# Gathering the rows of two experts at once from split rows in a mixture-of-experts trunk kernel

**Profiler page.** How to read it: one execution, slowest core, us unless ns; L and a number is a source line. 1 busy time by engine, 2 the same in 40 slices (tenths; PEclk the granted TensorE clock), 3 DMA queues, 4 the chain that set the end, 5 groups by cost and what they waited for, 6 DMA issues and landing times.

```text
span 1518.8 us, 19670 instructions
## 1 busy us (share of the span) xinstructions
PE 1480.0 (97%) x6889; PEld 1225.9 (81%) x6889; DVE 1205.2 (79%) x983; ACT 1009.0 (66%) x917; POOL 13.3 (1%) x25
## 2 busy tenths in 40 slices
PE   7989999999989999999999999999999999999996
PEld 6877888877877888888888888888888888888875
DVE  5876555457877888888888898898888889889884
ACT  6656434456656677777777677777777777777774
POOL 3000000000000000000000000000000000000000
PEclk9999999999989999999999999999999999999998
DMA  9514656554514899999999999999999999999980
GB/s 341 204 56 139 203 184 193 187 172 145 190 56 166 281 367 374 337 357 379 338 346 374 345 357 369 349 356 360 383 339 358 376 341 351 371 342 358 362 304 28
DMA packets 198647, 434.29 MB, mean 286 GB/s; under 512 B 7570, under 2 KB 32344, under 8 KB 198616
## 3 DMA queue, kind: packets, MB, share of 16 engines
q1 hardware_dynamic: 197224, 431.13, 79.6%
q0 software_dynamic: 1248, 2.69, 0.5%
q10 hardware_dynamic: 144, 0.07, 0.0%
HBM read 432.80 MB, written 1.05 MB: 286 GB/s over the span
## 4 chain that ended last, share of the span: by engine, by line
PE 94%; DVE 3%; ACT 2%; issue 0%; DMA 0%; SPq 0%; DVEq 0%; ACTq 0%
PE ps L319 29%; PE ps L321 29%; PE ps L320 29%; PE ps L1363 3%; PE ps L1713 2%; PE ps L1494 1%; ACT w_hi L304 0%; PE ps L1729 0%; PE ps L1727 0%; DVE w_lo L310 0%; PE ps L1499 0%; DMA h<-x_d 0%; DVE yc L875 0%; DVE x_lo L859 0%; ACT xb_hi L509 0%
## 5 line engine op out<-in xcount | busy, mean ns | idle before, releaser
L310 DVE TENSOR_TENSOR w_lo<-raw,w_hi 128x2048 fp32r<-128x2048 f32 (+1 forms) x411 | 933.8, 2280 | 208.5 <-ACT w_hi L304 207.2
L304 ACT ACTIVATE w_hi<-raw 128x2048 fp32r<-128x2048 f32 (+1 forms) x411 | 784.4, 1910 | 300.6 <-PE ps L321 299.2
L319 PE MATMUL ps<-w_hi,x_hi 128*128 128x512 f32 (+1 forms) x1184 | 471.4, 398 | 10.0 <-DVE w_lo L310 3.4
L321 PE MATMUL ps<-w_hi,x_lo 128*128 128x512 f32 (+1 forms) x1184 | 463.5, 391 | 0.0
L320 PE MATMUL ps<-w_lo,x_hi 128*128 128x512 f32 (+1 forms) x1184 | 463.2, 391 | 0.0
L319 PEld LDWEIGHTS ps<-w_hi,x_hi 128*128 128x128 f32 x1184 | 226.1, 191 | 56.4 <-issue 7.0
L321 PEld LDWEIGHTS ps<-w_hi,x_lo 128*128 128x128 f32 x1184 | 225.7, 191 | 47.3
L320 PEld LDWEIGHTS ps<-w_lo,x_hi 128*128 128x128 f32 x1184 | 225.8, 191 | 43.5
L319 PE MATMUL ps<-w_hi,ff_hi 128*128 128x512 f32 x528 | 206.2, 391 | 1.4 <-DVE ff_lo L1147 1.4
L321 PE MATMUL ps<-w_hi,ff_lo 128*128 128x512 f32 x528 | 205.6, 389 | 0.0
L320 PE MATMUL ps<-w_lo,ff_hi 128*128 128x512 f32 x528 | 205.4, 389 | 0.0
(11 more groups left out here) (238 smaller groups left out, 833.9 us busy)
## 6 DMA issues: line engine op xcount, KB each, us to landing
raw<-moe_w_gu_d SPq DMA_DIRECT2D x224, 1024.0 KB, 5.3
raw<-moe_w_down_d SPq DMA_DIRECT2D x112, 1024.0 KB, 5.6
raw<-ffn_w_gu_d SPq DMA_DIRECT2D x44, 512.0 KB, 4.5
raw<-w_in_d SPq DMA_DIRECT2D x20, 1024.0 KB, 5.1
raw<-ffn_w_down_d SPq DMA_DIRECT2D x10, 1024.0 KB, 4.9
raw<-w_out_d SPq DMA_DIRECT2D x8, 1024.0 KB, 5.4
raw<-ple_w_gate_d SPq DMA_DIRECT2D x8, 1024.0 KB, 6.5
raw<-w_in_d SPq DMA_DIRECT2D x4, 544.0 KB, 9.2
```

The lines of the kernel that those rows point to most:

```text
L304: nc.scalar.activation(w_hi[:, c % SPLIT, 0:w], raw[:, c % RING, 0:w], ACT.Copy).then_inc(hi_ready, 1)
L310: nc.vector.tensor_tensor(w_lo[:, c % SPLIT, 0:w], raw[:, c % RING, 0:w], w_hi[:, c % SPLIT, 0:w].bitcast(F32), ALU.subtract).then_inc(lo_ ...
L319: nc.tensor.matmul(acc, xh, wh, start=start, stop=False)
L321: return nc.tensor.matmul(acc, xl, wh, start=False, stop=stop)
```

**Timings so far.**

| quantity | value |
|---|---|
| time, median of 3 runs | 1516.26 us (1516.2 to 1520.89) |
| the profiled execution | 1520.58 us, span 1518.8 us |
| TensorE matmul busy, share of span | 1480.0 us, 97% |
| VectorE busy, ScalarE busy | 1205.2 us (79%), 1009.0 us (66%) |
| expert stage, 489 to 1477 us: TensorE, VectorE, ScalarE busy | 987.00, 868.01, 718.65 us |
| expert stage: granted clock, DMA share, rate | 1.00, 0.97, 353 GB/s |
| 491.0 to 494.4 us (first gather): granted clock, DMA share | 0.66, 0.00 |
| ScalarE rounding of a 128x2048 weight tile (mean) | 1910 ns |
| VectorE subtraction for a 128x2048 weight tile (mean) | 2280 ns |
| waits of 560 to 1480 us: ScalarE's rounding for TensorE | 197.7 us in 253 waits |
| waits of 560 to 1480 us: VectorE's subtraction for ScalarE | 106.6 us in 180 waits |

**Task.**

```python
def moe_swiglu(h, router_w, w_gu, w_down):
    ...
    logits = (xf @ router_w).astype(jnp.float32)
    top_val, top_idx = lax.top_k(logits, TOP_K)
    gates = jax.nn.softmax(top_val, axis=-1)
    ...
    xs = xf[row_tok].reshape(nb, EXPERT_BLOCK, d)

    def expert_block(args):
        xb, e = args
        return swiglu(xb, w_gu[e], w_down[e])

    ys = lax.map(expert_block, (xs, block_e)).reshape(m_rows, d)
    out = jnp.zeros((t, d), jnp.float32).at[row_tok].add(ys.astype(jnp.float32) * row_w[:, None])
    return out.astype(h.dtype).reshape(bsz, seq, d)
```

**Modification.**

`pick` holds the columns of two experts side by side (256 columns, fp32r). The gather runs once for each pair of experts. It multiplies `pick` with the high parts `rows_hi0` and `rows_hi1` and the low parts `rows_lo` of the normed rows, all fp32r, in place of the float32 rows. ScalarE and VectorE make these parts once, ahead of the first gather. In PSUM a gathered half takes two banks, so that in the loop the gather is done in two halves through banks 6 and 7: the first before the down products of the sixth block of the odd expert, the second after them, once the low part of the first half has been taken out. Each half is split by one instruction of 128x1024 on ScalarE and one on VectorE. `x_hi` and `x_lo` hold both experts' rows, and `gate_up` takes the half of its expert. The results' parts `y_hi` and `y_lo` move to another place. The loop over experts is one over pairs, with the last pair behind it. ScalarE's copy to `pickT` comes before the sixth block's first split, for even experts too.

```diff
@@ -146,7 +147,9 @@
         p_lo = sb("p_lo", [2, SEQ], F32R)
         zeros = sb("zeros", [512], F32R)
         with (nc.sbuf_tensor("z_front", [P, C_DV], F32), nc.sbuf_tensor("xb_lo0", [P, 4, SEQ], F32R) as xb_lo0,
-              nc.sbuf_tensor("z_mid", [P, D_IN - 4 * SEQ + Z_PAD], F32), nc.sbuf_tensor("xb_lo1", [P, 4, SEQ], F32R) as xb_lo1):
+              nc.sbuf_tensor("z_mid", [P, PICK_AT - C_DV - 4 * SEQ], F32), nc.sbuf_tensor("pick", [P, TT, 2 * P], F32R) as pick,
+              nc.sbuf_tensor("z_rest", [P, D_IN + C_DV + Z_PAD - PICK_AT - 4 * P], F32),
+              nc.sbuf_tensor("xb_lo1", [P, 4, SEQ], F32R) as xb_lo1):
             pass
         z = sb("z", [TT, D_IN])
         sb("z_end", [Z_END])
@@ -196,13 +203,12 @@
 
         silu_g, ff = z[:, 0, 0:512], z[:, 1, 0:512]
         g_row = z[:, 0, 512:512 + D]
-        pick = z[:, 1, 512:768].rearrange("p (t n) -> p t n", t=TT)
...
-        xe_hi, xe_lo = (a[:, 0:4, :].rearrange("p k (m n) -> p (k m) n", m=2) for a in (x_hi, x_lo))
-        y_hi, y_lo = (a[:, 4:8, :].rearrange("p k n -> p (k n)") for a in (x_hi, x_lo))
+        rows_lo = xb_hi[:, :, :].rearrange("p k n -> p (k n)").rearrange("p (t n) -> p t n", t=TT)
+        y_hi, y_lo = (a[:, :, :].rearrange("p k n -> p (k n)") for a in (xb_lo0, xb_lo1))
         end_hi, end_lo = (a[:, :, :].rearrange("p j n -> p (j n)") for a in (p_hi, p_lo))
         ps = ctx.enter_context(nc.psum_tensor("ps", [P, 8, 512], F32))
 
@@ -732,6 +739,9 @@
 
             act.wait_ge(logitT_ready, 1)
             nc.scalar.activation(gzT[0:2 * N_EXP, :], ps[0:2 * N_EXP, 4, 0:SEQ], ACT.Copy).then_inc(logitT_copied, 1)
+            for t, rows_hi in enumerate((rows_hi0, rows_hi1)):
+                act.wait_ge(xg_ready, t + 1)
+                nc.scalar.activation(rows_hi[:, :], xn[:, t, :], ACT.Copy).then_inc(rows_hi_ready, 1)
             act.wait_ge(chosen_ready, 2)
             nc.scalar.activation(e_gate[:, :, 1:1 + N_EXP], e_gate[:, :, 1:1 + N_EXP], ACT.Exp).then_inc(lexp_ready, 1)
             split_hi(act, T_UP[1] + 3)
@@ -739,12 +749,12 @@
             act.wait_ge(again_ready, 1)
             again = act.value_load(again_t[0:1, 0:1], min_val=0, max_val=1)
 
-            def expert_rows_hi(n):
-
-                for half in range(2):
-                    act.wait_ge(m_gathered, n * 2 + (half + 1))
-                    nc.scalar.activation(xe_hi[:, 4 * half:4 * half + 4, :],
-                                         ps[:, 6 + half, :].rearrange("p (k n) -> p k n", k=4), ACT.Copy).then_inc(m_xhi, 1)
+            def expert_rows_hi(pair, half, bank=6):
+
+                act.wait_ge(m_gathered, pair * 2 + (half + 1))
+                nc.scalar.activation(x_hi[:, 4 * half:4 * half + 4, :],
+                                     ps[:, bank:bank + 2, :].rearrange("p b (k n) -> p (b k) n", k=2), ACT.Copy
+                                     ).then_inc(m_xhi, 1)
 
             def expert_out_hi(half):
                 nc.scalar.activation(y_hi[:, 512 * half:512 * half + 512], ps[:, 4 + half, :],
@@ -778,40 +788,57 @@
                 for c in range(8, 12):
                     split_hi(act, T_MOE + c, g)
 
-            def gather_block(n, g, more):
-
+            def scatter_rows(n):
+                act.wait_ge(m_pickT, n + 1)
+                nc.scalar.activation(pickT[:, :], ps[:, 3, 0:SEQ], ACT.Copy).then_inc(m_pickT_copied, 1)
+
+            def even_expert(n, g0):
+                first_block(n, g0)
+                with act.Fori(1, N_MB - 2) as j:
+                    plain_block(g0 + j)
+                scatter_rows(n)
+                with act.Fori(N_MB - 2, N_MB) as j:
+                    plain_block(g0 + j)
+
+            def odd_expert(n, g0, pair=None):
+
+                first_block(n, g0)
+                with act.Fori(1, N_MB - 2) as j:
+                    plain_block(g0 + j)
+                scatter_rows(n)
+                g = g0 + (N_MB - 2)
                 split_hi(act, T_MOE + 6, g)
                 upper_T(g + 1)
-                act.wait_ge(m_pickT, n + 1)
-                nc.scalar.activation(pickT[:, :], ps[:, 3, 0:SEQ], ACT.Copy).then_inc(m_pickT_copied, 1)
                 split_hi(act, T_MOE + 7, g)
                 gate_of(T_MOE + 5, g)
                 for c in range(8, 11):
                     split_hi(act, T_MOE + c, g)
-                if more:
-                    expert_rows_hi(n + 1)
-                else:
+                if pair is None:
                     upper_T(g + 2, end_hi)
+                    split_hi(act, T_MOE + 11, g)
+                    return
+                expert_rows_hi(pair, 0)
                 split_hi(act, T_MOE + 11, g)
-
...
+            with act.Fori(0, again * (N_EXP // 2) + (N_EXP // 2 - 1)) as pair:
+                even_expert(pair * 2, pair * (2 * N_MB))
+                odd_expert(pair * 2 + 1, pair * (2 * N_MB) + N_MB, pair + 1)
+            even_expert(again * N_EXP + (N_EXP - 2), again * (N_EXP * N_MB) + (N_EXP - 2) * N_MB)
+            odd_expert(again * N_EXP + (N_EXP - 1), again * (N_EXP * N_MB) + (N_EXP - 1) * N_MB)
             g_end = again * (N_EXP * N_MB) + N_EXP * N_MB
             split_hi(act, T_MOE + 0, g_end)
             act.wait_ge(m_half, 1)
@@ -1217,19 +1244,19 @@
             for free in (m_act, m_lo):
                 dve.sem_inc(free, 1)
 
-            def picks(n):
+            def picks(pair):
 
                 for t in range(TT):
-                    nc.vector.tensor_scalar(pick[:, t, :], cst[:, K_IOTA:K_IOTA + P], slot_of[:, t, bass.ds(n, 1)], None,
-                                            ALU.is_equal).then_inc(m_pick, 1)
-
-            def expert_rows_lo(n):
-                for half in range(2):
-                    dve.wait_ge(m_xhi, n * 2 + (half + 1))
-                    nc.vector.tensor_tensor(xe_lo[:, 4 * half:4 * half + 4, :],
-                                            ps[:, 6 + half, :].rearrange("p (k n) -> p k n", k=4),
-                                            xe_hi[:, 4 * half:4 * half + 4, :].bitcast(F32),
-                                            ALU.subtract).then_inc(m_xlo, 1)
+                    for i in range(2):
+                        nc.vector.tensor_scalar(pick[:, t, i * P:(i + 1) * P], cst[:, K_IOTA:K_IOTA + P],
+                                                slot_of[:, t, bass.ds(pair * 2 + i, 1)], None,
+                                                ALU.is_equal).then_inc(m_pick, 1)
+
+            def expert_rows_lo(pair, half, bank=6):
+                dve.wait_ge(m_xhi, pair * 2 + (half + 1))
+                nc.vector.tensor_tensor(x_lo[:, 4 * half:4 * half + 4, :],
+                                        ps[:, bank:bank + 2, :].rearrange("p b (k n) -> p (b k) n", k=2),
+                                        x_hi[:, 4 * half:4 * half + 4, :].bitcast(F32), ALU.subtract).then_inc(m_xlo, 1)
 
             def expert_out_lo(n):
                 for half in range(2):
@@ -1247,6 +1274,10 @@
                     op1=ALU.add).then_inc(m_added, 1)
 
             picks(0)
+            for t, rows_hi in enumerate((rows_hi0, rows_hi1)):
+                dve.wait_ge(rows_hi_ready, t + 1)
+                nc.vector.tensor_tensor(rows_lo[:, t, :], xn[:, t, :], rows_hi[:, :].bitcast(F32),
+                                        ALU.subtract).then_inc(rows_lo_ready, 1)
 
             eg, eg2 = e_gate[:, :, 1:1 + N_EXP], e_gate[:, :, 1 + N_EXP:]
             link(nc.vector.tensor_reduce(top, logit[:, :, :], AX.X, ALU.max))
@@ -1295,42 +1327,52 @@
                 mult(g + 2, T_MOE + 7, g)
                 split_lo(dve, T_MOE + 11, g)
 
-            def gather_block(n, g, more):
-
+            def even_expert(n, g0):
+                first_block(n, g0)
+                with dve.Fori(1, N_MB) as j:
+                    plain_block(g0 + j)
+
+            def odd_expert(n, g0, pair=None):
+
+                first_block(n, g0)
+                with dve.Fori(1, N_MB - 2) as j:
+                    plain_block(g0 + j)
+                g = g0 + (N_MB - 2)
                 split_lo(dve, T_MOE + 6, g)
                 lower_T(g + 1)
-                if more:
+                if pair is not None:
                     dve.wait_ge(m_pickT, n + 1)
-                    picks(n + 1)
+                    picks(pair)
                 for c in range(7, 10):
                     split_lo(dve, T_MOE + c, g)
-                if more:
-                    split_lo(dve, T_MOE + 10, g)
-                    mult(g + 2, T_MOE + 7, g)
-                    expert_rows_lo(n + 1)
-                else:
+                if pair is None:
                     mult(g + 2, T_MOE + 7, g)
                     split_lo(dve, T_MOE + 10, g)
                     lower_T(g + 2, end_hi, end_lo)
+                    split_lo(dve, T_MOE + 11, g)
+                    return
+                split_lo(dve, T_MOE + 10, g)
+                mult(g + 2, T_MOE + 7, g)
+                expert_rows_lo(pair, 0)
+                split_lo(dve, T_MOE + 11, g)
```

(148 more changed lines are left out.)

**Outcome.** New time over old: 0.9943, so faster.

The changed kernel takes 1508.77 us (median of 5 runs, 1507.05 to 1511.32) against 1518.52 us for the kernel before (median of 5 runs, 1516.2 to 1520.89). The ratio is 0.9943 with a 95% interval of 0.9932 to 0.9954, so it is 8.7 us faster (7.0 to 10.3 us).

A forecast was written before the change was run, and what follows sets the result against it. The prediction took TensorE to bound the expert stage, busy 987.0 of 988 us. Its terms, 9.5 + 3.5 - 4.5 = 8.5 us faster, gave 1508 us, with a range of 1503 to 1515.

The forecast's parts named there:

- The price of a new matmul: Gather: a 256-column fp32r matmul costs about 0.118 us, scaled from 272 columns at 0.125, so 3.8 us per pair.
- No new wait in the loop: Loop gathers: the second half's low part is ready about 1 us before it is needed, so nothing charged.
- The first gather loses: Ahead of the first expert matmul: 4 us lost, perhaps 1 us more at the lower clock; 4.5 us in the sum.
- ScalarE's late start: First gather: VectorE's row subtractions and two more picks delay ScalarE's exponential, so its split and copy slip about 3 us.
- the wider split of the gathered rows `x`: First gather: the x split, now twice as wide, adds 1 us before the first expert matmul.
- The clock term: First gather: perhaps 1 us more lost at the lower clock (0.66) seen there.
- the loop: Expert loop: three pairs save 9.5 us, and the second expert's gather, moved into the first, saves 3.5 more.
- The counter-case: Expert stage: VectorE waits hold TensorE 4 to 5 us per pair, DMA lacks reserve; 1520 us; slower given 0.05.

**Why the prediction was right.**

The forecast was 1508 us, 8.5 us faster; measured were 1508.77 us and a ratio of 0.9943 (0.9932 to 0.9954), 8.7 us faster.

**The main cause** is TensorE time of the gather, the matmuls that bring an expert's rows together. In the expert stage TensorE is busy 987 of 988 us, so what is taken from it comes off the end as long as no other wait takes its place. A float32 gather for one expert held it 3.48 us, so two held it 6.96 us; the gather for two experts from split rows holds it 3.78 us. The period of two experts fell from 246.23 to 242.95 us, three times in the loop, and the second expert's gather went out of the loop, 3.48 us. Together that is 13.3 us, and the stretch from the first to the last block's multiplication of gate and up fell from 961.8 to 948.4 us, 13.4 us.

**It needs both parts of the change.** Gathering two experts at once from the float32 rows, with the moved buffers and wider splits of the change kept, took 6.71 us of TensorE for a pair and 1514.34 us in all (ratio 0.9979), with the expert stage 0.8 us shorter than before. Split rows with matmuls of 128 columns took 7.04 us for a pair, a period of 246.25 us, and 1525.52 us in all (ratio 1.0054); of what it lost against the changed kernel, 9.7 us lie between the first and the last multiplication and 7.2 us at the first gather. A float32 matmul costs by its columns, 0.218 us at 128 and about 0.42 us at 256. An fp32r matmul with a 128-wide weight load costs 0.110 us at 128 columns and 0.118 us at 256, so only there is the second half of the columns nearly free.
The Trainium skill, "FP8 and Floating Point Precision", section "TensorE Precision Notes", says that true FP32 takes four passes through the array. By that rule, 4 x 128 columns at 2.4 GHz are an estimated 0.213 us, and the trace agrees with its 0.218 us. The Trainium skill, "TensorE: Matmul & The Clock Gate", section "LDWEIGHTS (loading the stationary operand)", puts a weight load at the number of its columns over 1.2 GHz, by estimate 0.107 us for 128. The 0.110 us from one 128-column matmul to the next is near it, while the profile's own record of such a weight load lasts 0.19 us and overlaps the next one; that the weight load is what sets the 0.110 us was not tried by itself.

**The price of a new matmul** was taken from 272-column matmuls (0.125 us) and scaled to 0.118 us, 3.8 us for a pair. Measured were 0.118 us and 3.78 us. This step held.

**No new wait in the loop** was charged, since the second half of the gathered rows would have its low part ready about 1 us early. Measured: it is ready 0.71 us before the first matmul that reads it. The low part of the first half, for which the second gather half waits, is ready 1.17 us early. So the step held, with little to spare. With three quarters of the loop's gather left out, TensorE waited 0.56 us for the one and 0.20 us for the other, and the stretch from the first to the last multiplication got only 6.1 us shorter for 8.5 us of matmuls.

**The first gather loses** was right in kind and 1.1 us too large. Forecast were 3 us from ScalarE's late start, 1 us from the wider split of the gathered rows `x`, and part of 1 us for the clock, 4.5 us in all. From VectorE's first pick (its first instruction for the pick matrix) to the first expert matmul the time grew from 6.18 to 9.52 us, 3.3 us. ScalarE's weight split started 0.93 us after the first pick before and 3.59 us after it now, a slip of 2.7 us. From the start of the split of `x` to the first matmul it took 1.70 us and takes 2.37, 0.7 us more. The clock term was the one that did not come: the stretch from the first pick to the first multiplication grew by 3.4 us, no more than the two slips, so the low clock (0.66 from 491.0 to 494.4 us before, 0.67 from 484 to 489 us after) cost nothing further. Moving VectorE's part of the logits ahead of the row subtractions took 1.2 us off the 9.52, which shows that ScalarE's late start was a cause; the split of `x` then waited 0.98 us for the gather, so that the gather's end sets the rest.

**That the totals agree so closely is in part luck.** The expert stage gained 10.0 us where 8.5 were forecast, since the loop gave 13.4 for 13.0 and the first gather took 3.4 for 4.5. The ratio of the runs says 8.7 us (7.0 to 10.3), which allows for both numbers, and what makes up the 1.3 us between 10.0 and 8.7 is open. The 1508 us were counted from a median of 1516.26 us; in the runs beside the changed kernel the kernel before had 1518.52. The counter-case, in which VectorE or DMA gives the gain back at 1520 us, did not come. With 8.5 us more of gather left out, the kernel went on to 1499.81 us, at a DMA share that had been 0.97 before the change and was 0.98 after it; only the short waits for VectorE appeared.

**What to carry to other kernels.**

When a small matmul is repeated with a fresh weight load each time, look at the distance between starts for its width and its data type: here fp32r at 128 columns costs nearly what it does at 256, and float32 twice as much for twice the columns. Splitting float32 data into two fp32r parts paid here only with two experts' columns side by side. Gathering two experts at once from float32 rows took 0.8 us off the expert stage, and split rows at 128 columns made the kernel 8.2 us slower. Work moved from a loop to its front should be laid out by what waits for it there: an order on VectorE that looked harmless cost 1.2 us.

**What the runs showed of the hardware that was not expected.**

Cutting each fp32r matmul of 256 columns into two of 128 leaves the data the same and raises the cost of a pair's gather from 3.78 to 7.04 us. Ahead of the loop, those 64 matmuls met a granted clock of 0.50 from 489 to 500 us, and the first expert matmul came 15.3 us after the first pick in place of 9.5.

The first 512-column matmul after float32 matmuls starts its successor 0.32 us later (607.23 to 607.55 us) where 0.23 us is usual; after the fp32r gather it is 0.23 us (724.96 to 725.19 us). This may account for the 0.1 us per pair by which the period fell more than the gather's own time; it was not tried by itself.

The part ahead of the experts was 3.6 us shorter in the profile of the changed kernel, at a granted clock of 1.00 in place of 0.91 from 40 to 80 us, with no instruction changed there. The clock was 0.91 again in a second profile of the kernel before, and 0.96 to 1.00 in four variants of the changed kernel, so that it may be chance or come with the change's moved buffers. A difference of two profiles, here 13.5 us, has to be read by stretches before it is put down to a change; the runs say 8.7 us.
